# Three V sums, the copy of x and the order of a tail: the handover between two blocks of a decoder kernel

## The chip, the cores and the metric

The kernel runs on one core of a Trainium2 chip. The metric is device time in microseconds, from a few runs; one further execution was taken with the hardware profiler, and all rows below are of that one. Times in rows are microseconds from the start of its span.

## The reference

One decoder layer for 1024 prompt tokens and 8 sample tokens, all in float32, width 1024:

```
h = RMSNorm(x);  P = h @ w_in                      # 1024 x 2816
A = rwkv7(P[:, :1792]);  B = chunk_gmlp(P[:, 1792:])
x = x + concat(A, B) @ w_out                       # "x1"
h = RMSNorm(x);  q = h @ wq;  16 of 16384 experts for each of 8 heads
act = gelu(sum_d U[e] * h) * gate[e]
x = x + sum_e act[e] * V[e]                        # "x2"
x = x + (p @ ple_w) * sigmoid(RMSNorm(x) @ ple_gate_w)   # "x3"
y = RMSNorm(x)
```

Each token has 128 chosen experts (8 heads, 16 each), so 128 rows of U and 128 rows of V, 4 KB each, are fetched from HBM for every token.

## The kernel before

The tokens go in blocks of 128, one token to a partition: eight prompt blocks and one small block of the samples. Three pieces of work for three neighbouring blocks run side by side in one iteration i of `drive` (L422): the *front* of block i (norm, projections, time mixing, output projection, the choice of the experts), the *experts* of block i−1, and the *tail* of block i−2 (x2, the embedding gate, the last norm, the output). `late` chooses the second half of the heads of block i−1 in iteration i, beside its first experts.

The experts are 128 steps, in 32 units of four. POOL issues the gathers: one U row and one V row per token and step, into two rings of eight slots each (`gather_u` L699, `gather_v` L706), and waits there until a slot is free. VectorE does the *dot* of a U row with `peer_x`, the copy of the normed x in PSUM (L1749), one instruction of 1024 elements. After four dots ScalarE takes the GELU of their sums, VectorE multiplies by the gates (`weigh`, L1727), and the unit's four V rows are summed. `PE_SHARE` (L61) says how many of the four TensorE takes, by the unit's number: for each one ScalarE writes a diagonal matrix of the weights (L1280), and TensorE multiplies it with the V row into `acc` (L1047, two halves of two passes each). VectorE takes the others into `accv`, one instruction each (L1742). From unit 26 on TensorE takes all four.

The order of the work on each engine is fixed in the program. Every engine plays the same list of stages between its expert steps. A stage is played after step k as soon as the sum of the weights of the stages ahead of it, times 123, is less than (k + 1) times the sum of all weights:

```
for k in range(HK):
    expert(i, k // UNIT, k % UNIT)
    while done < total and before[done] * SPREAD < (k + 1) * span:
        next(run)
```

So `STAGE_WEIGHTS` (L157) sets which dots stand in front of which stage. With the sum of 3641 for iterations 2 to 7, `t_sum` comes after dot 0, `t_norm` and `t_turn` after dot 1, `t_xT` after dot 2, `gate0` after dot 3, `gate1` after dot 8, `win0` after dot 14.

At the *handover* from one block's experts to the next, `finish` (L1756) weighs the last unit and does VectorE's share of its sums. Then `handoff` (L1670) copies half of the gates and the normed x, and the next iteration begins. `take_sums` (L1683) adds accv to x, waits for TensorE's last V sum and adds `acc` to x in two halves: that is x2.

The tail on the engines: TensorE turns p (`t_pT`), multiplies it with ple's weights into two banks, turns the scaled x, and streams two gate matrices of four weight pieces each. ScalarE takes the square sum and the root of x2 (`rms_root` L1121), copies pT, evacuates ple0 and ple1, scales x into z, and applies the sigmoid to the gates. VectorE takes the reciprocal (L1338), evacuates the turned x with a factor (L1711), and does the gate products (L1718, L1719) and the last norm. SP loads the weights into four slots in the order in which they are used: two of ple, eight of the gates, then the front's. A slot is loaded again once TensorE has signalled it as used, so the third and fourth gate pieces wait for ple's matmuls.

After the eighth block a tail runs alone for block 8, together with the experts of the eight sample tokens (`peer_sample`), and then one for the samples.

Of the kernel before, what the change touches and what calls it, by code (L numbers as in the profile page):

```python
# [31 lines left out]
ACT = mybir.ActivationFunctionType  # L32
AX = mybir.AxisListType

P = 128
# [24 lines left out]

PE_SHARE = {0: 2, 3: 1, 9: 3, 13: 2, 26: 4}  # L61
MOST_PE = max(PE_SHARE.values())
# [88 lines left out]
def stages_of(i, has_tail, has_peer):  # L151
# [5 lines left out]
STAGE_WEIGHTS = {  # L157
    "t_sum": 33, "t_norm": 25, "t_turn": 15, "t_xT": 13, "gate2": 10, "gate": 94, "y_norm": 10, "y": 14, "norm": 12, "norm2": 12,
    "turn": 15, "xT": 14, "win5": 55, "win": 108, "ln_mean": 26, "ln_var": 20, "ln_root": 5, "ln_scale": 30, "shift": 19, "lora": 55,
# [29 lines left out]
def build(nc, a, outs):  # L189
# [14 lines left out]
    with ctx:  # L204
# [217 lines left out]
        def drive(front, tail, late, expert, finish, handoff, peer_sample, eng):  # L422

            def iteration(i, has_tail, has_peer):
                handoff(i)
                names = stages_of(i, has_tail, has_peer)
                run = play(by_turns(*([tail(i)] if has_tail else []), *([late(i - 1)] if has_peer else []), front(i)), names)
                before = [sum(stage_weight(name) for name in names[:k]) for k in range(len(names))]
                span = before[-1] + stage_weight(names[-1])
                total, done = len(names), 0  # L430
                if has_peer:
# [4 lines that stand above are left out]
                            done += 1  # L436
                for _ in run:
                    done += 1
                assert done == total
                if has_peer:  # L440
                    finish(i)
# [4 lines left out]
            iteration(NB, True, True)  # L446
            handoff(NB + 1)
            run = play(tail(NB + 1), TAIL_STAGES)
# [305 lines left out]
        def _(pe):  # L754
# [253 lines left out]
            def tail(i):  # L1008
                j = i - 2
                n = NS if isinstance(i, int) and j == NB else P  # L1010

                yield "t_norm"
                pe.wait_ge(sig("p_loaded"), 16 * j + 16)
                b = take(pe, i, "t_pT")
                settle(pe)
                turn(b[:, 0:n], ptile[0:n, 0:P])
                filled(i, "t_pT", turn(b[:, P:P + n], ptile[0:n, P:2 * P]))
                after_read(pe, i, "t_pT")
                w = [wpiece(pe, i, "ple", k) for k in range(2)]
# [70 lines left out]
        def _(act):  # L1090
# [155 lines left out]
            def tail(i):  # L1246
                j = i - 2
                n = NS if isinstance(i, int) and j == NB else P
                yield "t_norm"
                act.wait_ge(sig("x2_ready"), j + 1)  # L1250
                rms_root("n3", n, 6)
                b = see(act, i, "t_pT")
                has_read(i, "t_pT", fn(loraT[:, 0:2, 0:n], b[:, 0:2 * P].rearrange("p (k t) -> p k t", k=2)[:, :, 0:n], ACT.Copy))
                evac(i, "ple0", uv[0:n, 0:512], 512, n)
                evac(i, "ple1", uv[0:n, 512:1024], 512, n)
                yield "t_turn"
                act.wait_ge(sig("n3_rs"), j + 1)
                fn(z[0:n, :], x[0:n, :], ACT.Copy, scale=st[0:n, 8:9]).then_inc(sig("t_xn_ready"), 1)
                for c in range(2):
                    yield f"gate{c}"  # L1260
                    evac(i, f"gate{c}", xn_gate(c)[0:n, :], WC, n, ACT.Sigmoid)
# [33 lines left out]
        def _(ve):  # L1295
# [374 lines left out]
            def handoff(i):  # L1670

                if not isinstance(i, int) or 0 < i <= NB:
                    v.tensor_copy(pgate[:, 0:HK // 2], gate[:, 0:HK // 2])
                    v.tensor_copy(px[:, :], xn2[:, :]).then_inc(sig("handed"), 1)
# [130 lines left out]
```

## Time and profile before

| | |
|---|---|
| median of 3 runs | 4017.14 us (4015.83 to 4039.15) |
| profiled execution, its own time | 4015.68 us |
| its span | 4013.9 us |
| TensorE busy | 3003.8 us (75%) |
| VectorE (DVE) busy | 2943.2 us (73%) |
| ScalarE (ACT) busy | 867.0 us (22%) |
| GpSimd (POOL) busy | 2167.1 us (54%) |
| DMA | 1399.44 MB, mean 349 GB/s |
| dots (L1749) | 1024, 1215 ns each |
| V sums on TensorE | 592, four passes each (2368) |
| V sums on VectorE (L1742) | 424, 1286 ns each |

Busy shares are of the whole span, which holds stages with different limits. Rows name an instruction by its line, engine, operation, output and inputs. The handovers lie about 445 us apart; the copy of x (L1674) ran eight times, from 280.0 to 3400.6.

### The profile page before, as it was taken

Reading aid. Unit: us, or ns where it says so; the run is one execution under the profiler, and the core shown is the slowest. Engines: PE = TensorE matmul, PEld = TensorE weight load, DVE = VectorE, ACT = ScalarE, POOL = GpSimd, SP = SyncE. Lnnn points to the kernel's source line nnn. Section 1 sums busy time; section 2 is a strip of 40 time slices with the busy share of each in tenths; the row PEclk is TensorE's granted clock in tenths of the full one; section 3 lists DMA queues with packets and bytes.
Section 4 is the critical chain, followed back from the end, with each engine's and each line's share of the span. In section 5 each row is a group of like instructions: output and inputs, shape, how many; then the busy total and the mean of one; then the engine's idle time right before and its main releaser. Section 6 shows DMA issues by size and latency. Waiting matters only on the chain. (4 is left out here: it accounts for less than half of the span.)

```text
span 4013.9 us, 39400 instructions
## 1 busy us (share of the span) xinstructions
PE 3003.8 (75%) x11794; PEld 1696.7 (42%) x11794; DVE 2943.2 (73%) x6405; ACT 867.0 (22%) x1753; POOL 2167.1 (54%) x2142
## 2 busy tenths in 40 slices
PE   6757788778777787778776887778777888753775
PEld 3743455235542455336532455236533555211431
DVE  1458886788569886788579876888579876888582
ACT  1111311322122312321121212231122211220112
POOL 1016665567446764567456654567456654465440
PEclk9878899889999899989999899989999899976688
DMA  5069999999999999999999999999999999998975
GB/s 165 18 226 387 363 371 381 390 390 386 349 341 415 375 379 386 377 388 364 368 368 416 366 374 359 381 396 369 356 371 416 357 376 363 370 356 299 360 278 196
DMA packets 453858, 1399.44 MB, mean 349 GB/s; under 512 B 44129, under 2 KB 55681, under 8 KB 453650
## 3 DMA queue, kind: packets, MB, share of 16 engines
q0 software_dynamic: 297216, 1082.26, 69.6%
q1 hardware_dynamic: 156434, 314.66, 21.2%
q8 instruction: 99, 1.62, 0.2%
q14 instruction: 109, 0.89, 0.1%
HBM read 1386.84 MB, written 9.93 MB: 348 GB/s over the span
## 5 line engine op out<-in xcount | busy, mean ns | idle before, releaser
L704 POOL DMA_INDIRECT uring<-in_peer_u_dram,eidx x1024 | 1059.8, 1035 | 1073.6 <-DVE ph L1749 539.7
L1047 PE MATMUL peer_acc<-vring,dg 128*128 128x512 f32 x2368 | 1230.5, 665 | 334.0 <-ACT dg L1095 318.0
L716 POOL DMA_INDIRECT vring<-in_peer_v_dram,eidx x1024 | 1071.5, 1046 | 673.1 <-PE peer_acc L1047 370.4
L1749 DVE CUSTOM_DVE_ANT_0 uring<-uring,peer_x 128x1024 f32<-128x1024 f32 x1024 | 1232.8, 1215 | 57.0 <-DMA uring<-in_peer_u_dram,eidx 33.0
L1047 PEld LDWEIGHTS peer_acc<-vring,dg 128*128 128x128 f32 x2368 | 477.4, 213 | 934.7 <-issue 531.6
L799 PE MATMUL bank<-wbuf,xT 128*128 128x512 f32 (+3 forms) x1440 | 662.8, 604 | 188.9 <-DMA wbuf<-in_w_in_dram 127.5
L1742 DVE SCALAR_TENSOR_TENSOR accv<-vring,pact,accv 128x1024 f32<-128x1024 f32 x424 | 545.4, 1286 | 47.1 <-issue 44.1
L799 PEld LDWEIGHTS bank<-wbuf,xT 128*128 128x128 f32 (+1 forms) x1440 | 256.2, 186 | 580.1 <-issue 277.1
L904 PE MATMUL bank<-xT,wbuf 128*128 128x128 f32 (+1 forms) x2304 | 291.2, 283 | 64.4 <-DMA wbuf<-in_peer_wq_dram 61.7
L904 PEld LDWEIGHTS bank<-xT,wbuf 128*128 128x128 f32 x2304 | 282.7, 202 | 89.2 <-DMA wbuf<-in_peer_wq_dram 74.4
L1095 ACT ACTIVATE dg<-ident,pact 128x128 f32<-128x128 f32 x592 | 200.5, 392 | 488.0 <-DVE pact L1730 474.4
L1095 ACT ACT_TABLE_LOAD x212 | 272.0, 1283 | 19.5 <-DMA z<-in_x_prompt_dram 13.6
L1095 ACT ACTIVATE pg<-ph 128x4 f32<-128x4 f32 x257 | 52.4, 204 | 778.7 <-DVE ph L1749 761.4
L760 PE MATMUL bank<-ident,z 128*128 128x128 f32 (+1 forms) x288 | 51.0, 335 | 193.9 <-ACT z L1095 109.2
L1576 DVE MAX8 sv<-feat 128x8 f32<-128x128 f32 (+1 forms) x144 | 41.8, 290 | 145.4 <-ACT feat L1095 140.5
L760 PEld LDWEIGHTS bank<-ident,z 128*128 128x128 f32 (+1 forms) x288 | 41.6, 179 | 221.9 <-issue 221.9
L1730 DVE TENSOR_TENSOR pact<-pg,pgate 128x4 f32<-128x4 f32 x256 | 40.8, 160 | 111.0 <-ACT pg L1095 110.2
L1095 ACT ACTIVATE xm<-bank 128x512 f32<-128x512 f32 (+1 forms) x36 | 19.9, 553 | 418.4 <-PE bank L904 418.4
L1478 DVE TENSOR_TENSOR x<-bank,x 128x512 f32<-128x512 f32 (+1 forms) x18 | 12.4, 691 | 112.1 <-PE bank L799 112.1
L1749 DVE DVE_READ_ACCUMULATOR2_ANT ph<- 128x1 f32 x1024 | 84.0, 82 | 0.0
L1095 ACT ACTIVATE uv<-bank 128x512 f32<-128x512 f32 (+4 forms) x61 | 31.4, 527 | 236.0 <-PE bank L799 184.9
L1024 PE MATMUL bank<-wbuf,loraT 128*128 128x512 f32 (+1 forms) x72 | 48.9, 843 | 39.5 <-ACT loraT L1095 39.5
(295 smaller groups left out, 3168.7 us busy)
## 6 DMA issues: line engine op xcount, KB each, us to landing
wbuf<-in_w_in_dram SPq DMA_DIRECT2D x198, 512.0 KB, 11.8
wbuf<-in_peer_wq_dram SPq DMA_DIRECT2D x144, 512.0 KB, 9.0
wbuf<-in_w_out_dram SPq DMA_DIRECT2D x72, 512.0 KB, 8.4
wbuf<-in_ple_gate_w_dram SPq DMA_DIRECT2D x72, 512.0 KB, 6.8
uring<-in_peer_u_dram,eidx POOLq DMA_INDIRECT x1024, 7.1
vring<-in_peer_v_dram,eidx POOLq DMA_INDIRECT x1024, 7.1
wbuf<-in_ple_w_dram SPq DMA_DIRECT2D x18, 512.0 KB, 11.4
ms<-in_shift_mu_dram SPq DMA_DIRECT2D x9, 896.0 KB, 11.5
```

The costliest lines, as they stand in the source:

```text
L704: gp.indirect_dma_start(uring[:, s, :], None, peer_u, expert_rows(n, j)).then_inc(sig(f"u{s}_full"), 16)
L716: gp.indirect_dma_start(vring[:, s, :], None, peer_v, expert_rows(n, j)).then_inc(sig(f"v{s}_full"), 16)
L760: return nc.tensor.transpose(out, in_, ident[0:n, 0:n])
L799: last = mm(b[0:n, 0:width(name)], xT[:, k, 0:n], w[:, j, :], start=(k == 0), stop=(k == KT - 1))
L904: last = mm(b[:, c * P:c * P + n], w[:, j, c * P:(c + 1) * P], xT[:, k, 0:n], start=(k == 0 and c == 0), stop=(k == KT - 1 and c == 3))
L1024: last = mm(b[0:n, :], loraT[:, k, 0:n], w[k][0][:, c * 512:(c + 1) * 512], start=(k == 0), stop=(k == 1))
L1047: last = mm(acc[c][:, :], dg[:, n % 2, at, :], vring[:, s, c * 512:(c + 1) * 512], start=(n + at == 0), stop=(n == UNITS - 1 and j == pe_e ...
L1095: return nc.scalar.activation(out, in_, f, **kw)
L1576: link(v.max(val[:, 0:8], s))
L1730: tt(pact[:, n % 2, :], pg[:, n % 2, :], pgate[:, n * UNIT:(n + 1) * UNIT], ALU.mult).then_inc(sig("act_ready"), 1)
L1742: ins = stt(accv[:, :], vring[:, s, :], act_j, accv[:, :], ALU.mult, ALU.add)
L1749: v.tensor_tensor_reduce(out=uring[:, s, :], in0=uring[:, s, :], in1=px[:, :], scale=1.0, scalar=0.0, op0=ALU.mult, op1=ALU.add, accum_out ...
```

## The change

- Unit 31 gives TensorE one V sum (row 2 of the four) and VectorE three, where TensorE had all four.
- `handoff` of the next block is called at the end of an iteration ahead of `finish`, not at the start of the next one. So on VectorE the copies of the gates and of x stand ahead of the last weighing and of VectorE's V sums of the last unit. A wait for all dots of the block is added ahead of the copies.
- Three stage weights rise: `t_sum` 33 to 60, `t_norm` 25 to 40, `t_turn` 15 to 50. The sum for iterations 2 to 7 becomes 3718, and by the rule above `t_sum` comes after dot 0, `t_norm` after dot 1, `t_turn` after dot 3, `t_xT` after dot 4, `gate0` after dot 5, `gate1` after dot 10, `win0` after dot 16; from `wout0` (after dot 97) on nothing moves by more than one dot.
- TensorE turns p in `t_sum`, ahead of `t_norm`; ScalarE copies pT in `t_sum`, ahead of its wait for x2. ScalarE evacuates ple0 and ple1 in `t_xT`, behind the scaled x, where they stood ahead of it.

```diff
--- before.py
+++ after.py
@@ -58,7 +58,7 @@
 SPREAD = 123
 SHIFT_COLS = [slice(c, min(c + 512, PA)) for c in range(0, PA, 512)]
 
-PE_SHARE = {0: 2, 3: 1, 9: 3, 13: 2, 26: 4}
+PE_SHARE = {0: 2, 3: 1, 9: 3, 13: 2, 26: 4, 31: 1}
 MOST_PE = max(PE_SHARE.values())
 RMS_EPS, LN_EPS, GN_EPS = 1e-6, 1e-5, 64e-5
 NEG = -3.0e38
@@ -155,7 +155,7 @@
 
 
 STAGE_WEIGHTS = {
-    "t_sum": 33, "t_norm": 25, "t_turn": 15, "t_xT": 13, "gate2": 10, "gate": 94, "y_norm": 10, "y": 14, "norm": 12, "norm2": 12,
+    "t_sum": 60, "t_norm": 40, "t_turn": 50, "t_xT": 13, "gate2": 10, "gate": 94, "y_norm": 10, "y": 14, "norm": 12, "norm2": 12,
     "turn": 15, "xT": 14, "win5": 55, "win": 108, "ln_mean": 26, "ln_var": 20, "ln_root": 5, "ln_scale": 30, "shift": 19, "lora": 55,
     "lora_add": 22, "kk": 34, "gmlp": 36, "key": 26, "bonus": 38, "kk_norm": 30, "cum": 18, "hats": 26, "masked_v": 28,
     "h_turn": 42, "h_products": 32, "h_TT": 38, "h_TI": 42, "h_merge": 48, "h_update": 18, "h_update5": 8, "h_solve": 28,
@@ -422,7 +422,6 @@
         def drive(front, tail, late, expert, finish, handoff, peer_sample, eng):
 
             def iteration(i, has_tail, has_peer):
-                handoff(i)
                 names = stages_of(i, has_tail, has_peer)
                 run = play(by_turns(*([tail(i)] if has_tail else []), *([late(i - 1)] if has_peer else []), front(i)), names)
                 before = [sum(stage_weight(name) for name in names[:k]) for k in range(len(names))]
@@ -437,6 +436,7 @@
                 for _ in run:
                     done += 1
                 assert done == total
+                handoff(i + 1)
                 if has_peer:
                     finish(i)
             iteration(0, False, False)
@@ -444,7 +444,6 @@
             for i in range(2, NB):
                 iteration(i, True, True)
             iteration(NB, True, True)
-            handoff(NB + 1)
             run = play(tail(NB + 1), TAIL_STAGES)
             for name in TAIL_STAGES:
 
@@ -1009,12 +1008,13 @@
                 j = i - 2
                 n = NS if isinstance(i, int) and j == NB else P
 
-                yield "t_norm"
+                yield "t_sum"
                 pe.wait_ge(sig("p_loaded"), 16 * j + 16)
                 b = take(pe, i, "t_pT")
                 settle(pe)
                 turn(b[:, 0:n], ptile[0:n, 0:P])
                 filled(i, "t_pT", turn(b[:, P:P + n], ptile[0:n, P:2 * P]))
+                yield "t_norm"
                 after_read(pe, i, "t_pT")
                 w = [wpiece(pe, i, "ple", k) for k in range(2)]
                 for c in range(2):
@@ -1246,16 +1246,18 @@
             def tail(i):
                 j = i - 2
                 n = NS if isinstance(i, int) and j == NB else P
+                yield "t_sum"
+                b = see(act, i, "t_pT")
+                has_read(i, "t_pT", fn(loraT[:, 0:2, 0:n], b[:, 0:2 * P].rearrange("p (k t) -> p k t", k=2)[:, :, 0:n], ACT.Copy))
                 yield "t_norm"
                 act.wait_ge(sig("x2_ready"), j + 1)
                 rms_root("n3", n, 6)
-                b = see(act, i, "t_pT")
-                has_read(i, "t_pT", fn(loraT[:, 0:2, 0:n], b[:, 0:2 * P].rearrange("p (k t) -> p k t", k=2)[:, :, 0:n], ACT.Copy))
-                evac(i, "ple0", uv[0:n, 0:512], 512, n)
-                evac(i, "ple1", uv[0:n, 512:1024], 512, n)
                 yield "t_turn"
                 act.wait_ge(sig("n3_rs"), j + 1)
                 fn(z[0:n, :], x[0:n, :], ACT.Copy, scale=st[0:n, 8:9]).then_inc(sig("t_xn_ready"), 1)
+                yield "t_xT"
+                evac(i, "ple0", uv[0:n, 0:512], 512, n)
+                evac(i, "ple1", uv[0:n, 512:1024], 512, n)
                 for c in range(2):
                     yield f"gate{c}"
                     evac(i, f"gate{c}", xn_gate(c)[0:n, :], WC, n, ACT.Sigmoid)
@@ -1670,6 +1672,7 @@
             def handoff(i):
 
                 if not isinstance(i, int) or 0 < i <= NB:
+                    wait_pos(ve, sig("u_used"), (i - 1) * HK)
                     v.tensor_copy(pgate[:, 0:HK // 2], gate[:, 0:HK // 2])
                     v.tensor_copy(px[:, :], xn2[:, :]).then_inc(sig("handed"), 1)
                     ve.wait_ge(sig("handed"), i)
```

## Rows read from the trace of the kernel before

**Rows 1.** The page: busy share of the 16 DMA engines in 40 slices of the span, in tenths.
```profile
DMA  5069999999999999999999999999999999998975
```

**Rows 2.** Windows behind the third handover: busy time by engine, TensorE's clock, DMA share, GB/s.
```profile
1180.00:1190.00 10.00, 5.37 (x8) 2.03 (x8) 2.52 (x5) 4.91 (x8) 3.74 (x4) 0.83 0.64 214
1190.00:1200.00 10.00, 8.17 (x24) 3.81 (x24) 8.64 (x27) 3.43 (x5) 3.06 (x4) 1.00 0.90 313
1200.00:1210.00 10.00, 8.85 (x20) 3.72 (x21) 9.31 (x43) 4.89 (x9) 7.16 (x8) 1.00 0.99 380
1210.00:1220.00 10.00, 5.68 (x12) 2.11 (x12) 9.83 (x21) 4.06 (x6) 5.41 (x5) 1.00 1.03 415
```

**Rows 3.** Timeline, VectorE, third handover: start, length, instruction, [idle before it <- releaser].
```profile
1164.94 0.16 DVE L1730 TENSOR_TENSOR pact<-pg,pgate 128x4 f32<-128x4 f32 x1 [0.27 <-ACT pg L1095]
...
1165.26 1.22 DVE L1674 COPY peer_x<-z 128x1024 f32<-128x1024 f32 x1
...
1168.70 1.22 DVE L1692 TENSOR_TENSOR x<-x,accv 128x1024 f32<-128x1024 f32 x1
...
1178.42 1.29 DVE L1695 TENSOR_TENSOR x<-peer_acc,x 128x512 f32<-128x512 f32 x2 [8.50 <-PE peer_acc L1047]
...
1180.15 1.22 DVE L1749 CUSTOM_DVE_ANT_0 uring<-uring,peer_x 128x1024 f32<-128x1024 f32 x1 [0.44 <-DVE x L1695]
...
1182.75 0.16 DVE L1338 RECIPROCAL st<-st 128x1 f32<-128x1 f32 x1 [1.37 <-ACT st L1095]
...
1191.08 1.29 DVE L1711 TENSOR_TENSOR xT<-bank,vecs 128x512 f32<-128x512 f32 x2 [7.05 <-PE bank L760]
```

**Rows 4.** Timeline, TensorE (PE, weight loads PEld) and ScalarE (ACT), same handover.
```profile
1162.62 15.70 PE L1047 MATMUL peer_acc<-vring,dg 128*128 128x512 f32 x32 [4.53 <-ACT dg L1095]
...
1172.14 0.19 PEld L1047 LDWEIGHTS peer_acc<-vring,dg 128*128 128x128 f32 x1 [0.24 <-issue]
...
1181.13 1.28 ACT L1095 ACT_TABLE_LOAD   x1
...
1183.24 5.37 PE L1024 MATMUL bank<-wbuf,loraT 128*128 128x512 f32 x8 [4.70 <-ACT loraT L1095]
...
1189.14 1.14 ACT L1095 ACTIVATE z<-x,st 128x1024 f32<-128x1024 f32 x1
```

**Rows 5.** Timeline, POOL's gathers and SP's loads (SPq), same handover.
```profile
1160.14 0.93 POOL L716 DMA_INDIRECT vring<-in_peer_v_dram,eidx  x1 [0.30 <-DVE ph L1749]
...
1168.84 1.89 POOL L716 DMA_INDIRECT vring<-in_peer_v_dram,eidx  x1 [0.31 <-issue]
...
1182.19 0.94 POOL L704 DMA_INDIRECT uring<-in_peer_u_dram,eidx  x1 [5.25 <-DVE ph L1749]
...
1188.73 0.89 SPq L390 DMA_DIRECT2D wbuf<-in_ple_gate_w_dram  x2
```

**Rows 6.** The page: a V sum on VectorE (busy, mean ns); V gathers, us to landing.
```profile
L1742 DVE SCALAR_TENSOR_TENSOR accv<-vring,pact,accv 128x1024 f32<-128x1024 f32 x424 | 545.4, 1286 | 47.1 <-issue 44.1
...
vring<-in_peer_v_dram,eidx POOLq DMA_INDIRECT x1024, 7.1
```

**Rows 7.** Waits over the whole span: who waited for whom, us in total, times, longest.
```profile
DVE x L1695 <- PE peer_acc L1047: 63.3, 8, 10.0
...
DVE uring L1749 <- DMA uring<-in_peer_u_dram,eidx: 33.0, 30, 5.8
```

**Rows 8.** Timeline, last handover: POOL, VectorE, TensorE.
```profile
3901.48 0.93 POOL L716 DMA_INDIRECT vring<-in_peer_v_dram,eidx  x1 [0.30 <-issue]
...
3913.51 1.29 DVE L1695 TENSOR_TENSOR x<-peer_acc,x 128x512 f32<-128x512 f32 x2 [9.98 <-PE peer_acc L1047]
...
3927.37 7.11 PE L799 MATMUL bank<-wbuf,xT 128*128 128x512 f32 x16 [0.99 <-DVE xT L1711]
...
3945.23 5.74 PE L799 MATMUL bank<-wbuf,xT 128*128 128x512 f32 x8 [10.75 <-DMA wbuf<-in_ple_gate_w_dram]
```

## The prediction

> **What bounds the kernel now.** The page comes first. No engine is full over the span: VectorE is busy for 73% of it and TensorE for 75%, while the DMA line stands at nine tenths or more in nearly every slice [rows 1]. So the transfers set the pace on average, and what can be won lies in stretches where they thin out. The windows around the third handover show one: 214 GB/s in the ten microseconds from 1180, 313 and 380 in the next two, and 415 from 1210 on [rows 2]. With 415 as the full rate, the lost time there is 10 × (1 − 214/415) + 10 × (1 − 313/415) + 10 × (1 − 380/415) = 4.8 + 2.5 + 0.8 = 8.1 us.
>
> VectorE's timeline says why [rows 3]. It weighs the last unit at 1164.94, copies x, does one dot, adds accv into x until 1169.92, and then waits 8.50 us for TensorE. The two half-adds close x2 at 1179.71. After a dot it waits 1.37 us for the root and after another 7.05 us for the transposed x. On TensorE [rows 4] one row holds the last two units together: 32 passes, eight V sums, from 1162.62 to 1178.32. ple starts only at 1183.24, and ScalarE scales x at 1189.14, behind both evacuations of ple. POOL then has no free U slot: its gather at 1182.19 had been held 5.25 us by VectorE's dots [rows 5]. That hole is a consequence of VectorE's stop. The wait view gives 63.3 us in 8 handovers for the first stop alone [rows 7], so the handovers are alike.
>
> **The change, part by part,** on this handover's clock (block 2 to 3).
>
> *Three V sums move.* TensorE drops 12 of the 32 passes. Each takes 0.19 + 0.24 = 0.43 us at the full clock [rows 4], so it ends 12 × 0.43 = 5.2 us sooner, at 1173.1. ScalarE drops three diagonals, off the path. VectorE gains three sums of 1.286 us [rows 6], 3.9 us. They lie in its 8.50 us wait.
>
> *x is copied ahead of the last weighing.* 0.20 + 1.22 us move from behind the weighing to in front of it; nothing is added. The copy covers the GELU. Weighing and the last diagonal come 1.4 us later, at 1166.4, which costs nothing while TensorE is on unit 30: its 16 passes run until 1173.1 − 4 × 0.43 = 1171.4. The new wait, on all dots of the block, holds the copy and, behind it, the weighing and the sums; the last dot is the instruction before it, so it costs its own latency. VectorE's order: weighing 1166.4, sums to 1170.3, dot to 1171.5, accv into x to 1172.8. TensorE at 1173.1 still comes last, by 0.3 us. The half-adds end at 1173.2 + 1.29 = 1174.5, against 1179.7: 5.2 us. If the sums' rows land late, VectorE comes last instead: the third sum starts at 1169.0, its gather left POOL at 1161.07, and the median landing is 7.1 us [rows 5, 6]. That is 0.8 us to spare; 2 us more of landing would cost about 1 us.
>
> *pT and ple come forward.* The transpose of p and ScalarE's copy of it no longer wait for x2. They follow TensorE's last sum, and ple (5.37 us) runs about 1174.3 to 1179.7 beside the norm; before, it ended at 1188.6. Its two weight slots come free 9 us sooner, so SP's next two gate loads, issued at 1188.73 [rows 5], go out near 1180. That queue moves in the same order. Ple's banks are held longer; nobody needs them before the shift stage.
>
> *The scaled x goes ahead of ple's evacuations.* These two move behind it and hide under the gate's matmuls.
>
> *The stage weights.* Summing the weights (3641 before, 3718 after) puts the root's reciprocal after dot 3 instead of dot 1, the transposed x after dot 4 instead of 2, the first gate after 5 instead of 3. The end of the block stays where it was. From x2 at 1174.5 the root takes 3.0 us, as it did (1179.71 to 1182.75), to 1177.5. Dots 1 to 3 take 0.44 + 3 × 1.2 and end at 1178.6, so the reciprocal loses 1.1 us to them. The first GELU of the new block now stands ahead of the scaled x on ScalarE: it waits for dot 3, its table load takes 1.28 us [rows 4] and ends by 1178.8. So x is scaled from 1179.0 to 1180.2, TensorE is free since 1179.7, and VectorE takes the transposed x 0.8 us later, as before (1190.28 to 1191.08), at 1181.0 against 1191.08. That is 10.1 us earlier with two more dots (2.4 us) done: a lead of 12.5 us for VectorE. TensorE's first sum of the new block now stands in front of the first gate and takes back 2 to 3 us of the gate's lead.
>
> *POOL.* Dot 1 now ends near 1176.2, before POOL comes for that slot at 1176.9, so the 5.25 us hold goes. Against that, the gather at 1168.84 took 1.89 us under the add of accv into x, against 0.94 for the others [rows 5], so the new sums may stretch gathers: nothing at the least, 3 × 0.95 = 2.9 us a handover at the most. The Trainium skill (GPSIMD Engine Reference, section 8, Key points) says that POOL shares its SBUF interfaces with VectorE and contends with VectorE instructions that have two SBUF inputs, which a V sum has. By that rule the upper end would hold at every handover and 7 × 2.9 = 20 us would be given back; the trace agrees with the rule on the one gather at 1168.84. I take 0.4, near the lower end: of the gathers shown only the one under a two-input add was long, and gathers run ahead of the dots there.
>
> *What becomes of the lead.* Bounds per handover: 12.5 us if VectorE paces the rest of the block, nothing if the transfers do and the hole only moves. I take the refilled hole: the 4.8 us whose cause goes, and half of the 3.3 after 1190, where the rings refill: 6.5, less 0.4 for POOL: 6.1. Seven handovers stand inside the steady run: 43 us.
>
> *The last handover* [rows 8]. x2 closes at 3914.8. TensorE's end would come 5.2 us sooner, but the last V rows left POOL only at 3902.4. With the median landing of 7.1 us the third sum runs from 3909.5 to 3910.8, the adds end at 3913.3, and x2 gains 1.5 us; with a landing under 5 us it gains some 4. As ple no longer stands in the way, the root, the scaling, the turn and the evacuation of x follow in 3.0 + 0.2 + 1.1 + 0.8 + 1.3 = 6.4 us, and the gate starts at 3919.7 at the latest against 3927.37. The second gate waited 10.75 us for weights that stand behind the sample's rows in SP's queue; that queue moves forward with it. 7.7 us, and 1.5 (a fifth of it, as an estimate) from the sample's own tail, which has the same order with 8 tokens and no dots: 9, between 4 and 13.
>
> Sum: 43 + 9 = 52. The profiled execution took 4015.7 us (span 4013.9 and 1.8 around it): 3963.7. The median of the runs shown is 1.5 above it: **3965**.
>
> **The rivals.** *The transfers take it back.* From 1210 on the rate is 415 GB/s [rows 2]. If the lead only lengthens later waits for weights and leaves holes there, the last handover alone counts: 4017 − 9 = 4008. For it: DMA slices that are full nearly everywhere [rows 1]. Against: the hole is a real loss of transfer time, and its cause goes.
>
> *VectorE paces the block.* It then keeps the whole 12.5 us: 7 × 12.5 + 9 = 96.5, so 3921. For it: VectorE waited for U rows only 33.0 us in the whole span [rows 7]. Against: it works under a full DMA line there.
>
> *Slower: the dots put ahead of the root run on the transfers' clock.* A dot needs 1.05 MB of U and V rows, 2.5 us at 415 GB/s. If dots 2 and 3 wait for rows, the root and everything behind it starts 2 × 2.5 us later, and the three sums add 3.9: 8.9 × 7 − 9 = 53 us, so 4070. It decides where a U row of unit 0 lands after x2. The first dot after x2 started 0.44 us behind it [rows 3], which speaks against.
>
> **How the numbers follow.** The forecast (3940 to 3985) 0.56, the transfers' rival 0.25, VectorE's 0.12, the slower one 0.07. The range takes in the bounds of both neighbours: 3920 to 4009. A measurement of this kernel can tell about 1% from no change, here 3977. The forecast's part below it is about 0.48; with VectorE's case, faster 0.60. Within 1%: the forecast's upper end, the transfers' case and a little of the slower, 0.34. Slower 0.06.
>
> **What would show it.** VectorE's wait before the half-adds falls from 8.5 to under 1 us, and that before the transposed x from 7 to under 1.5; ple's matmuls end before x is scaled; POOL's 5.25 us hold goes; the rate in the 20 us behind x2 is above 380 GB/s. If all of it holds and the time stays, the transfers' rival is right; later waits for weights would then have grown. A wait for U rows before dots 2 or 3 shows the slower one; a third sum starting well after 1169 on this clock shows late rows.

## The result: a third to a half of the forecast

The changed kernel took 4001.15 us (median of 18 runs, 3975.86 to 4017.15); the kernel before, run beside it, took 4022.99. The ratio is 0.9943, with a 95% interval of 0.9925 to 0.996: some 23 us faster. The forecast was 3965 against 4017.14, a ratio of 0.987. So the direction came true and the size did not.

**The handover does what was forecast.** VectorE's timeline of the changed kernel, third handover; the columns are those of [rows 3]:

```profile
1168.56 0.20 DVE L1676 COPY pgate<-gate 128x64 f32<-128x64 f32 x1
...
1169.92 0.16 DVE L1733 TENSOR_TENSOR pact<-pg,pgate 128x4 f32<-128x4 f32 x1
1170.12 4.13 DVE L1745 SCALAR_TENSOR_TENSOR accv<-vring,pact,accv 128x1024 f32<-128x1024 f32 x3
...
1177.12 1.29 DVE L1698 TENSOR_TENSOR x<-peer_acc,x 128x512 f32<-128x512 f32 x2 [0.37 <-PE peer_acc L1047]
...
1182.28 0.16 DVE L1340 RECIPROCAL st<-st 128x1 f32<-128x1 f32 x1
...
1184.78 1.29 DVE L1714 TENSOR_TENSOR xT<-bank,vecs 128x512 f32<-128x512 f32 x2 [1.14 <-PE bank L759]
```

The first instruction behind the block's last dot starts at 1168.56, against 1164.94 in [rows 3]. Taking off these 3.62 us puts both on one clock. (By the start of the last dot it would be 3.86; the 0.24 us between them change no reading below.) The wait for TensorE's sum is 0.37 us instead of 8.50, and that for the transposed x 1.14 instead of 7.05. The transposed x is taken at 1181.2, against 1191.08 before and 1181.0 in the forecast.

TensorE, ScalarE, POOL and SP there:

```profile
1166.47 10.55 PE L1047 MATMUL peer_acc<-vring,dg 128*128 128x512 f32 x20 [3.98 <-ACT dg L1095]
...
1177.90 3.67 PE L1024 MATMUL bank<-wbuf,loraT 128*128 128x512 f32 x8 [0.67 <-ACT loraT L1095]
```
```profile
1182.84 1.13 ACT L1095 ACTIVATE z<-x,st 128x1024 f32<-128x1024 f32 x1
```
```profile
1170.74 1.48 POOL L703 DMA_INDIRECT uring<-in_peer_u_dram,eidx  x1 [0.31 <-issue]
1172.52 1.12 POOL L703 DMA_INDIRECT uring<-in_peer_u_dram,eidx  x1 [0.30 <-issue]
1173.95 1.11 POOL L715 DMA_INDIRECT vring<-in_peer_v_dram,eidx  x1 [0.30 <-issue]
```
```profile
1181.70 0.89 SPq L390 DMA_DIRECT2D wbuf<-in_ple_gate_w_dram  x2
```

TensorE's row has 20 passes left of 32 [rows 4]. ple is done at 1181.57, before x is scaled. The gate loads go out 10.6 us sooner on the common clock than at 1188.73 [rows 5]. No gather in the 20 us behind the copy is held. The windows of [rows 2], read 3 us later to match, show the hole filled (columns: length, busy time and instructions of TensorE, its weight loads, VectorE, ScalarE and POOL, then granted clock, DMA share, GB/s). In the 20 us right behind x2 the rate is 397 GB/s, where the prediction asked for more than 380:

```profile
1183.00:1193.00 10.00, 8.88 (x23) 4.40 (x24) 8.58 (x27) 3.80 (x6) 7.56 (x9) 0.83 1.03 408
1193.00:1203.00 10.00, 7.88 (x18) 2.95 (x16) 8.01 (x26) 6.68 (x10) 7.87 (x8) 1.00 1.03 416
```

**Yet the steady blocks keep less than half of it.** From the first copy of x to the eighth, seven blocks, the profile shows 3120.8 us, and 3120.6 in the kernel before. Behind the eighth copy 613.3 us became 604.3. This holds for one pair of executions, 5.7 us apart where the medians lie 22 apart: a second execution of the kernel after (e1 below) has 3096.9 and 608.0 us. So where the 22 us lie cannot be read from one profile; what both executions show is that more than half of the 9 to 10 us that each handover gives is lost again within its block. A large part of it goes 280 to 320 us behind the copy, in the recurrence's last products: SR (products with the recurrent state ST), dS (the update of ST) and Y (the outputs), each for two halves of the heads and, SR and dS, in two rounds. One window of 35 us, from 285 us behind the third copy (the block after the handover above), in the kernel before:

```profile
1450.26:1485.26 35.00, 28.95 (x215) 22.26 (x213) 25.89 (x49) 6.22 (x13) 18.04 (x19) 0.99 0.89 343
```

The same in the kernel after:

```profile
1453.67:1488.67 35.00, 33.24 (x191) 27.07 (x189) 19.34 (x37) 2.14 (x5) 15.14 (x16) 0.71 0.79 299
```

The third pair of numbers is VectorE: 19.34 us of work where 25.89 were done. TensorE is busier, at a granted clock of 0.71 instead of 0.99, and the DMA rate falls to 299 GB/s, so a new hole has opened later. VectorE's timeline in that stretch of the kernel after names what it waits for, SR (`sm` in the first half, `wbuf` in the second) and Y (`feat`):

```profile
1456.74 0.41 DVE L1660 TENSOR_TENSOR sm<-bank,sm 64x256 f32<-64x256 f32 x1 [4.14 <-PE bank L985]
...
1481.43 0.42 DVE L1669 TENSOR_TENSOR feat<-bank,wbuf 128x256 f32<-128x256 f32 x1 [4.38 <-PE bank L1004]
```

The wait view over five blocks (third to eighth copy; us in total, times, longest), in the kernel before:

```profile
DVE wbuf L1658 <- PE bank L986: 13.4, 10, 2.0
...
DVE sm L1658 <- PE bank L986: 12.7, 5, 2.5
...
DVE feat L1667 <- PE bank L1005: 10.9, 10, 2.0
...
DVE ST L1662 <- PE bank L996: 2.8, 10, 0.3
```

and in the kernel after:

```profile
DVE sm L1660 <- PE bank L985: 26.8, 10, 4.1
DVE feat L1669 <- PE bank L1004: 24.9, 8, 4.4
...
DVE wbuf L1660 <- PE bank L985: 11.3, 10, 1.4
...
DVE ST L1664 <- PE bank L995: 6.0, 5, 1.5
```

The four rows sum to 39.8 us before and 69.0 after: 29.2 in five blocks, 5.8 a block, 41 in seven. This sum of four rows is the *recurrence waits* below. In the second execution it is 75.0.

### The profile page after: what moved, and what is told of

The parts are those of the page before. It is cut to its first block, busy times and chain, and to the rows that moved or that the text cites. A ratio compares the mean times of both kernels' runs of the same rounds, so it can differ in the third digit from the quotient of the medians.

```text
span 4008.2 us, 39196 instructions
## 1 busy us (share of the span) xinstructions
PE 2989.5 (75%) x11698; PEld 1711.5 (43%) x11698; DVE 2973.8 (74%) x6429; ACT 866.3 (22%) x1735; POOL 2184.8 (55%) x2142
## 4 chain that ended last, share of the span: by engine, by line
PE 34%; DVE 28%; DMA 23%; issue 8%; ACT 5%; PEld 2%; POOL 1%; SPq 0%; DVEq 0%; ACTq 0%; PEldq 0%; POOLq 0%
PE peer_acc L1047 10%; DMA wbuf<-in_w_in_dram 8%; DVE uring L1752 7%; PE bank L798 6%; DMA wbuf<-in_peer_wq_dram 5%; DVE accv L1745 3%; DMA wbuf<-in_w_out_dram 3%; PE bank L903 3%; DMA wbuf<-in_ple_gate_w_dram 3%; DMA vring<-in_peer_v_dram,eidx 2%; PE bank L759 2%; PE bank L966 2%; PE bank L964 1%; ACT L1095 1%; PE bank L940 1%
## 5 line engine op out<-in xcount | busy, mean ns | idle before, releaser
L703 POOL DMA_INDIRECT uring<-in_peer_u_dram,eidx x1024 | 1072.1, 1047 | 990.2 <-issue 533.2
L1047 PE MATMUL peer_acc<-vring,dg 128*128 128x512 f32 x2272 | 1197.6, 671 | 312.6 <-ACT dg L1095 288.8
L798 PE MATMUL bank<-wbuf,xT 128*128 128x512 f32 (+3 forms) x1440 | 673.8, 609 | 256.4 <-DMA wbuf<-in_w_in_dram 168.1
L1047 PEld LDWEIGHTS peer_acc<-vring,dg 128*128 128x128 f32 x2272 | 464.6, 216 | 890.2 <-issue 537.4
L1745 DVE SCALAR_TENSOR_TENSOR accv<-vring,pact,accv 128x1024 f32<-128x1024 f32 x448 | 575.6, 1285 | 61.9 <-issue 43.7
L1095 ACT ACTIVATE feat<-bank 128x512 f32<-128x512 f32 (+1 forms) x79 | 46.9, 594 | 212.2 <-PE bank L798 154.0
L759 PE MATMUL bank<-ident,feat 128*64 128x128 f32 x256 | 45.7, 338 | 62.1 <-ACT ft L1095 32.8
## 6 DMA issues: line engine op xcount, KB each, us to landing
wbuf<-in_ple_gate_w_dram SPq DMA_DIRECT2D x72, 512.0 KB, 10.6
```

Of the source, the lines that this page charges most:

```text
L703: gp.indirect_dma_start(uring[:, s, :], None, peer_u, expert_rows(n, j)).then_inc(sig(f"u{s}_full"), 16)
L759: return nc.tensor.transpose(out, in_, ident[0:n, 0:n])
L798: last = mm(b[0:n, 0:width(name)], xT[:, k, 0:n], w[:, j, :], start=(k == 0), stop=(k == KT - 1))
L1047: last = mm(acc[c][:, :], dg[:, n % 2, at, :], vring[:, s, c * 512:(c + 1) * 512], start=(n + at == 0), stop=(n == UNITS - 1 and j == pe_e ...
L1095: return nc.scalar.activation(out, in_, f, **kw)
L1745: ins = stt(accv[:, :], vring[:, s, :], act_j, accv[:, :], ALU.mult, ALU.add)
```

## The experiments

Three theories were put up. **A**: the new stage weights lift the sum from 3641 to 3718 and so shift every later stage by one or two dots, and some of these stages fit worse there. **B**: the transfers take the lead back whatever the order. **C**: TensorE's lower clock in that stretch is the cause. All ratios below are against the kernel before, run on the same chip beside the kernel tried.

### The whole change, and its weights alone

**e1_after_again**: the kernel after, unchanged, once more.

> The changed kernel unchanged, for a second profile. In the first, VectorE's lead behind the handover (transposed x 9.7 us earlier, two more dots done) was gone 340 us behind the copy of x, and the granted TensorE clock in the 20 us from 300 behind the copy was 0.67 on average against 0.99 before. If that dip belongs to the kernel, it stands at the same place here in at least four of six blocks; if it is chance, it is elsewhere or gone, and the time differs by some 10 us with it. Time 3990 to 4015 either way.

One run: 3977.78 us, at the fast end of the 18 runs of the kernel after. The granted clock 300 to 320 us behind the copy was 0.65 (mean of six blocks; 0.67 in the first profile, 0.99 before), so the dip belongs to the kernel and not to one execution.

**e2_old_weights**: the change with the weights of before.

```
-    "t_sum": 60, "t_norm": 40, "t_turn": 50,
+    "t_sum": 33, "t_norm": 25, "t_turn": 15,
```

> The changed kernel with the three stage weights of before (33, 25, 15). Theory A (stage order: the new weights shift every later stage by one or two dots against the units of four, and VectorE waits more in the solve, state and output stages 280 to 340 us behind the copy): those waits fall back to before's 12 us a block and the lead stays, 30 to 50 us faster than before. Theory B (transfers take the lead back, wherever the stages lie): within 10 us of the changed kernel. Theory C (TensorE's lower clock in that stretch takes it back): the time goes with the clock there, about 5 us a block.

3957.31 us, ratio 0.9844 [0.9808, 0.9881]. The recurrence waits are 39.8 us again, and the clock at 300 to 320 us is 0.92.

**e3_weights_only**: the kernel before with the new weights and nothing else.

```
-    "t_sum": 33, "t_norm": 25, "t_turn": 15,
+    "t_sum": 60, "t_norm": 40, "t_turn": 50,
```

> The kernel before with the three new stage weights alone. A: slower than before by 15 to 40 us, with the longer waits 280 to 340 us behind the copy. B: within 5 us of before; the two dots move into VectorE's waits at the handover (2.4 us a block at most). C: the time goes with the clock in that stretch.

4068.63 us, ratio 1.01 [1.0069, 1.0131]. Alone too the weights cost 1%, about 40 us. The recurrence waits are 81.1 us, and the clock at 300 to 320 us is 0.69.

**e4_rest_aligned**: the new weights, made up for at the gates, so that the sum is 3641 again and all from `win0` on stands after the same dots as before.

```
-    ... "gate2": 10, "gate": 94, ...
+    ... "gate2": 9, "gate": 56, ...
```

> The changed kernel with the weight of each gate lowered from 94 to 56 and that of the last gate stage from 10 to 9, so that the sum is again 3641 and every stage from the first window on comes after the same dot as before; the handover is as changed. A: the lead of some 10 us stays through the block, 40 us or more faster than before. B: within 10 us of the changed kernel. C: by the clock in that stretch.

3964.19 us, ratio 0.9856 [0.9828, 0.9883]. The recurrence waits are 39.8 us and the clock is 0.97. So the new places in the tail cost nothing that these runs can tell; what costs is that the rest of the block moves with them. B falls as the cause of what the weights cost, since e2 and e4 keep their gain with the same transfers. The transfers still take a part: in e2 the lead of VectorE falls from 10.0 us at dot 30 to 5.3 at dot 50, and TensorE waits for V rows in the five blocks,

```profile
PE peer_acc L1047 <- DMA vring<-in_peer_v_dram,eidx: 29.3, 15, 3.8
```

where the kernel before has no such wait. A stands, and C is open, because the low clock went with the shift in all four.

### Clock or place

**e5_dense**: the kernel after with wide products put into the stretch, ahead of each wait of SR1, dS0 and dS1 (the taking of the PSUM bank moves ahead of these waits with them, in SR0 too).

```
+                    if q == 1:
+                        mm(b[:, :], ident[:, :], m_level[:, 0:4, :].rearrange("p a b -> p (a b)"), start=True, stop=True)
+                    pe.wait_ge(sig(f"ST{g}_ready"), 2 * i + q + 1)
...
+                    mm(b[:, :], ident[:, :], m_level[:, 0:4, :].rearrange("p a b -> p (a b)"), start=True, stop=True)
+                    after_read(pe, i, f"SR{g}{q}")
```

> The kernel after, with six further 128x512 matmuls a block on TensorE (identity by a constant tile, overwritten by the products that follow) ahead of the waits of SR1, dS0 and dS1 of both halves, 280 to 320 us behind the copy, where its granted clock had fallen from 0.99 to 0.67. They cost 6 x 0.25 to 0.5 us of TensorE a block, in which it waits anyway, so 0 to 0.3% if they change nothing else. Theory C (the lower clock in that stretch is the cause, its denser work brings it back): granted clock at 300 to 320 us behind the copy 0.9 or more, VectorE's waits for SR and Y back to those of the kernel before, ratio 0.980 to 0.988 against the kernel before. Theory A (the later stages stand one or two dots off the units of four, and the clock is only a companion): ratio 0.993 to 0.998 whatever the clock does. If the clock stays near 0.67, the run tells nothing on C.

4025.67 us, ratio 0.9997 [0.9976, 1.0018], above what either theory gave. The clock at 300 to 320 us rose to 1.00, but the recurrence waits grew to 87.7 us. Within them the wait for Y fell from 24.9 to 14.2 us, and those for SR and ST grew. The window that answers to the two above:

```profile
1451.89:1486.89 35.00, 34.31 (x208) 23.06 (x206) 16.67 (x36) 1.49 (x4) 15.07 (x16) 0.90 0.75 278
```

VectorE does still less (16.67 us) at a higher clock. The matmuls cost something of their own: in this window the six take 1.02 to 2.08 us of TensorE each, 8.5 together, where 0.25 to 0.5 each were expected. The control has to show what that does to the time.

**e11_dense_old**: the same matmuls in the change with old weights (e2).

> Control for the run with six further 128x512 matmuls a block: the same matmuls in the change with old weights, where the granted clock at 300 to 320 us is 0.92 without them. If their own cost is what ate a gain by the clock in the kernel after (0.9943 to 0.9997 there), they cost about 0.5% here too or more: ratio 0.988 to 0.993. If the clock was worth nothing and the matmuls cost only where they fall on waiting products, the ratio stays within 0.3% of 0.9844: 0.982 to 0.987.

4003.8 us, ratio 0.9961 [0.994, 0.9983]. They cost 1.2% there, more than the 0.9% at most that was expected, and 0.5% in the kernel after. So they are no clean probe: at full clock in both, old weights are still ahead by 0.36%, and the recurrence waits are 70.0 against 87.7 us, but the cost of the matmuls is in both. By their total time they do not say what the clock's share is.

**e6_solve_aligned**: the new weights, made up for at the merges, so that the stages from the solve on stand as before, and those from `win` to the merges still one to three dots late.

```
-    ... "h_merge": 48, ...
+    ... "h_merge": 40.3, ...
```

> The kernel after with the weight of the twelve merge stages lowered from 48 to 40.3, so that the sum of the weights is 3641 again: the stages from the solve on (280 us behind the copy and later) stand after the same dots as in the kernel before, to one dot, while all from the first gate product to the third merge stay one to three dots later, as in the kernel after. If the cost sits at 280 to 340 us alone (theory A as far as it named that stretch, and theory C): ratio 0.982 to 0.988, granted clock at 300 to 320 us 0.9 or more. If it comes from the shifted w_in products, recurrence inputs or merges: ratio 0.992 to 1.000.

3971.1 us, ratio 0.9856 [0.9833, 0.9878]. The recurrence waits are 32.0 us. The late projections and merges cost nothing in the end, and the cost is behind the merges.

**e9_late_solve**: e2, with the two solves, SR, dS and Y at the dots of the kernel after. By the rule of the weights the second half's last update and the group norm's first stage move by a dot with them; the expectation has all other stages in place.

```
-    ... "h_update5": 8, ... "gn_mean": 20, ...
+    ... "h_update5": 18, ... "gn_mean": 0, ...
```

> The change with the old weights (3957.31 us, ratio 0.9844 in its own run) and one shift alone: the two solves, the products SR and dS and the outputs Y of both halves stand after the dots at which the kernel after has them (most of them one dot later), by 10 more on the weight ahead of them for each half and 20 less on the first stage of the group norm; every other stage stays. If the dots of these twelve stages are what the new weights cost (theory A, narrowed): ratio 0.990 to 0.997, with VectorE's waits for SR and Y as in the kernel after and the granted clock low at 300 to 320 us behind the copy. If the cost lies in the group norm, the solve's neighbours or everything together: 0.983 to 0.988.

3975.67 us, ratio 0.9901 [0.987, 0.9933], against 0.9844 [0.9808, 0.9881]: twelve stages, eight of them one dot later, and the two beside them cost 0.57%, about 23 us, little more than the intervals together allow. Its wait view over five blocks:

```profile
DVE sm L1660 <- PE bank L985: 33.6, 10, 4.6
...
DVE wbuf L1660 <- PE bank L985: 13.0, 10, 1.7
DVE feat L1669 <- PE bank L1004: 9.4, 5, 1.9
...
DVE ST L1664 <- PE bank L995: 3.5, 5, 0.7
```

59.5 us instead of 39.8: 3.9 a block, 28 in seven. The clock at 300 to 320 us is 0.92, as in e2, though the expectation had it low. TensorE's timeline shows what one dot changes. With old weights, at one block's first SR:

```profile
1890.53 1.10 PE L983 MATMUL bank<-ST,wbuf 64*128 64x64 f32 x8
1891.47 1.05 PE L985 MATMUL bank<-ST,ft 64*128 64x64 f32 x8
1892.45 1.98 PE L1047 MATMUL peer_acc<-vring,dg 128*128 128x512 f32 x4
1894.37 1.10 PE L983 MATMUL bank<-ST,wbuf 64*128 64x64 f32 x8
1895.31 1.05 PE L985 MATMUL bank<-ST,x 64*128 64x64 f32 x8
```

and with the twelve stages late:

```profile
1888.04 1.98 PE L1047 MATMUL peer_acc<-vring,dg 128*128 128x512 f32 x4
1889.95 1.10 PE L983 MATMUL bank<-ST,wbuf 64*128 64x64 f32 x8
1890.90 1.05 PE L985 MATMUL bank<-ST,ft 64*128 64x64 f32 x8
1891.79 1.05 PE L983 MATMUL bank<-ST,wbuf 64*128 64x64 f32 x8
1892.68 1.72 PE L985 MATMUL bank<-ST,x 64*128 64x64 f32 x8
```

With old weights the first half's SR stands ahead of a V sum (L1047, four passes, 1.98 us) and the second half's behind it, with a dot for VectorE in between. One dot later both stand behind the V sum. VectorE's timeline of the late kernel shows a wait of 4.52 us where the old weights have 2.55:

```profile
1892.06 0.42 DVE L1660 TENSOR_TENSOR sm<-bank,sm 64x256 f32<-64x256 f32 x1 [4.52 <-PE bank L985]
```

The order is not all that changed there. From 1892 to 1900 the granted clock of e9 is 0.61 and 0.54 in two stretches of 4 us, where e2 has 1.00. From dot 84 to dot 98 e9 takes 2.6 to 2.8 us longer than the kernel before in five of six blocks, and 1.1 in the one in which the clock was low for a shorter time. So most of this price comes with the clock too; at most some 1.1 us a block is the order's own.

**e10_early_solve**: the mirror, the kernel after with SR, dS and Y moved back to the dots of before (the group norm's first stage moves back with them).

```
-    ... "h_update5": 8, ... "gn_mean": 20, ...
+    ... "h_update5": 0, ... "gn_mean": 36, ...
```

> The mirror: the kernel after with its new weights, and only SR, dS and Y of both halves moved back to the dots at which the kernel before has them (8 less on the weight ahead of each half's solve, 16 more on the first stage of the group norm; the solves themselves stay a dot late). Theory A, narrowed: ratio 0.982 to 0.988. Otherwise 0.992 to 0.998, as the kernel after.

3959.5 us, ratio 0.9857 [0.9833, 0.9882]: of these ten stages five move, by one dot each (the first half's first SR stays a dot late), and with the group norm's first stage that brings back 0.86%, about 35 us: nearly all that was missing against e2. Its recurrence waits sum to 50.0 us, and its window is back at 26.20 us of work for VectorE, at a granted clock of 0.85:

```profile
1448.27:1483.27 35.00, 24.90 (x190) 20.33 (x188) 26.20 (x50) 3.38 (x8) 18.96 (x19) 0.85 0.89 343
```

At 300 to 320 us the clock is 0.87 here with the gain back, 0.92 in e9 with a loss, and in e8 0.80 with the full gain. So the time does not follow the clock of that stretch. But the stretch holds more than the products that VectorE waits for, and this does not yet speak against C. The Y products by themselves do settle it. Their rows, the same product in the third copy's block, in the kernel before and in the kernel after:

```profile
1474.50 0.39 PE L1004 MATMUL bank<-wbuf,z 128*128 128x64 f32 x2
```
```profile
1479.05 0.63 PE L1003 MATMUL bank<-wbuf,z 128*128 128x64 f32 x2
```

TensorE is never idle there in the kernel after, at a granted clock of 0.50, its lower level; VectorE has little left to do, POOL's gathers stop, and the DMA rate falls to 22 GB/s:

```profile
1468.67:1473.67 5.00, 5.00 (x25) 4.88 (x25) 2.92 (x5) 0.00 (x0) 2.13 (x2) 0.50 0.88 326
1473.67:1478.67 5.00, 5.00 (x32) 4.77 (x31) 1.26 (x3) 0.00 (x0) 0.00 (x0) 0.50 0.45 148
1478.67:1483.67 5.00, 5.00 (x16) 3.63 (x16) 2.06 (x4) 0.00 (x0) 0.00 (x0) 0.50 0.12 22
```

From VectorE's last read of SR to its last read of Y, block by block (second to seventh copy), with the clock over the Y products:

| kernel | us | clock |
|---|---|---|
| before, e2, e4, e6, e7, e8, e9, e10, e12 | 7.8 in every block | 1.00 |
| after | 13.8, 13.8, 14.0, 7.8, 13.8, 7.8 | 0.50, and 1.00 where it took 7.8 |
| e1 (the same kernel) | 13.9, 13.8, 7.8, 13.9, 13.8, 13.8 | the same |
| e3 weights only | 7.8, 14.0, 13.8, 13.9, 13.9, 13.9 | the same |

The kernel after itself has both: where the clock stayed up, the block loses nothing there; where it fell, it loses 6.0 us. Over six blocks that is 4.0 us a block in the first execution and 5.0 in the second, so 28 to 35 us in seven blocks, as an estimate, of the 40 between 0.9943 and 0.9844. So A and C are not rivals but two ends of one chain: the shifted places bring the clock down (in 14 of 18 blocks of the three executions with all new places, in none of the 54 of the nine other kernels in the table), and the slow Y products cost the time. In e5 the Y products ran at full clock, and this stretch took 9.8 us with the wide products in it; but the way from the last merge to the last SR took 25.5 us instead of 20.1, more than the clock gave.

The lead of VectorE through a block shows where each kernel loses it. Each value is the start of that row behind the copy of x, as a mean of six blocks (second to eighth copy), less the same in the kernel before, in us; negative is earlier:

| row | after | e2 old weights | e9 late solve | e10 early solve |
|---|---|---|---|---|
| transposed x, L1714 | −9.1 | −10.3 | −10.2 | −9.1 |
| last norm's y | −4.6 | −10.3 | −10.1 | −4.7 |
| last merge | −5.5 | −4.6 | −3.5 | −6.3 |
| first half's last SR | −4.5 | −4.6 | 0.0 | −6.5 |
| second half's last SR | −5.5 | −4.6 | −1.1 | −6.2 |
| last Y | −1.5 | −4.6 | −1.1 | −6.2 |
| last wout | +0.5 | −4.2 | +1.7 | −4.9 |
| next copy | −1.3 | −6.4 | −1.7 | −7.6 |

At the last merge all four have 3.5 to 6.3 us. From there to the last Y the kernel after loses 4.0 us and e9 2.4, while e2 and e10 lose next to nothing. The kernel after loses its 4.0 behind the second half's last SR, where the Y products run; e9 has lost its 2.4 by then. (A stage that stands a dot later has one more dot done ahead of it, so the rows at the merge and at the first half's SR are a little better than they look for the kernels with late places; the rows from the second half's SR on stand after the same dots in all.) The later gates of the kernel after cost it 4.5 us in the tail, but at the last merge it is no worse than e2. Two executions differ, too: in e1 the kernel after has −7.4 at the last merge, −2.4 at the last Y and −4.0 at the next copy.

### What the other parts are worth

**e7_share_only**: the kernel before with the new table of shares alone.

```
-PE_SHARE = {0: 2, 3: 1, 9: 3, 13: 2, 26: 4}
+PE_SHARE = {0: 2, 3: 1, 9: 3, 13: 2, 26: 4, 31: 1}
```

> The kernel before with 31: 1 in the table of shares alone: three of the last four V sums on VectorE, nothing else. By the sum of the prediction the half-adds start about 5 us sooner and VectorE has 0.5 us more of sums a block; the old order of the tail (ple ahead of the scaled x) holds the front 5.3 us as before, and the two dots between the half-adds and xT stay, so most of the lead is waited away again: ratio 0.994 to 1.000. If the share is what carries the gain of the whole change: 0.984 to 0.990.

3999.74 us, ratio 0.9928 [0.9901, 0.9954], between the two values expected.

**e8_old_copy**: old weights, share and tail order, the copy of x where it was (`handoff(i)` at the head of the iteration, without the new wait).

> The share and the new order of the tail with the old weights, but the copy of x (and of the gates) at the head of the next block, behind the last gate product, as in the kernel before. Against it stands the run with old weights and the copy moved (3957.31 us, ratio 0.9844). The prediction costed the moved copy at nothing by itself, since VectorE waits there for TensorE's sum: expected ratio 0.983 to 0.988. If the copy is what starts the sums early: 0.990 to 1.000, with 1.5 to 2 us later half-adds in each handover.

3964.83 us, ratio 0.9836 [0.9811, 0.9862], against 0.9844 with the copy moved: the move is worth nothing, as costed.

**e12_old_tail**: old weights, share and copy moved, and the tail in the order of before (pT and ple's evacuations ahead of the scaled x, behind the root).

> The share and the moved copy with the old weights, but ScalarE's and TensorE's order in the tail as before: pT and both ple evacuations ahead of the scaled x, and the half-adds' root behind them. By the runs so far the share alone gives 0.9928 and share with tail order 0.9836; if the parts add, this run gives 0.990 to 0.996, and the tail order is worth 0.8% with the share done. If the copy instead of the tail's order frees the front: 0.982 to 0.988.

3988.9 us, ratio 0.9937 [0.9914, 0.996], against 0.9844: with the share done, the order of the tail is worth 0.9%. So share 0.7, copy 0, tail 0.9, and the weights against them about −1.

The change with the weights of before (e2, or with the copy left alone e8) is 1.6% faster than the kernel before, where the change as made is 0.6% faster; e4, e6 and e10 (0.9856 and 0.9857) lie within the noise of it.

## Why the prediction was wrong

**The step that failed** is the one on the stage weights: "The end of the block stays where it was." The sentence is true of the stages from `wout0` on (dot 97 in both), but everything between the tail and there was put at nothing with it, without a reason. The weights were costed at the handover alone: 1.1 us for the reciprocal behind dots 1 to 3, and 2 to 3 us of the gate's lead. The sums stood in that very paragraph, 3641 and 3718. Every stage's place is the sum ahead of it, set against the whole, so the 77 more moved nearly everything up to the group norm: `win0` from dot 14 to 16, the first half's SR from 88 to 89, its Y from 92 to 93. What the runs show in its place: +1.0% by itself (e3), −1.0% when taken out of the change (0.9943 to 0.9844), and 0.86% of it by five stages of the recurrence and the one behind them moved one dot (e10). The trace shows the way: with the new places TensorE's clock falls to 0.50 over the Y products in most blocks, and the stretch up to the last Y takes 13.8 us instead of 7.8. The prediction had no term for the clock.

**The terms of the handover held.** On the common clock TensorE's sum ended at 1173.4 (forecast 1173.1), the half-adds at 1174.8 (1174.5), the reciprocal came at 1178.7 (1178.6), the scaled x at 1179.2 (1179.0), the transposed x at 1181.2 (1181.0). ple took 3.67 us instead of the 5.37 taken over from [rows 4], off the path. The last handover and tail, forecast at 9 (4 to 13), gave 9.0 us behind the eighth copy in this execution and 5.3 in e1, and its parts divide otherwise, so the 9.0 is partly luck: x2 gained 0.1 us of the 1.5 forecast (514.05 us behind the eighth copy, 514.19 before), since the third V sum waited 3.87 us for its row, and the gate starts 7.3 us behind x2 (6.4 in the forecast, 12.6 before). TensorE still waits for the second gate's weights there, less than the 10.75 us of [rows 8]:

```profile
3925.25 9.11 PE L798 MATMUL bank<-wbuf,xT 128*128 128x512 f32 x16 [0.83 <-DVE xT L1714]
3943.29 3.49 PE L798 MATMUL bank<-wbuf,xT 128*128 128x512 f32 x4 [8.93 <-DMA wbuf<-in_ple_gate_w_dram]
```

**The lead that is kept** was set at 6.1 us a handover, by the hole refilled. With the weights out of the way it is 6.4 at the next copy in e2, but 4.0 to 7.6 in e4, e6, e8 and e10, and the ratios are 0.9836 to 0.9857, against 0.987 in the forecast. So the size fits the change without its new weights. That is partly luck: the sum got there by a refilled hole, and no run tests that reckoning. In e2 the handover gives 10.3 us, and half of it goes at dots 30 to 50, with the waits for V rows shown above.

**POOL.** The gathers under the three sums (the third only under the end of the last) took 1.48, 1.12 and 1.11 us where those beside them take 0.94: 0.9 us on this handover, where 0.4 was taken and 2.9 was the upper end. By the Trainium skill (GPSIMD Engine Reference, section 8, Key points) POOL contends with VectorE instructions that have two SBUF inputs. The trace agrees that gathers under such sums are longer, by 0.2 to 0.5 us each here and not by 0.95.

**The rivals.** The transfers' rival gave 4008 and came nearer to the time, for a wrong reason, and the prediction's own test would have named it: "If all of it holds and the time stays, the transfers' rival is right; later waits for weights would then have grown." It would have misled: they had grown. TensorE's wait for w_in's pieces over five blocks was 80.1 us before and, in the kernel after,

```profile
PE bank L798 <- DMA wbuf<-in_w_in_dram: 111.2, 62, 3.4
```

But in e10, with the full gain:

```profile
PE bank L798 <- DMA wbuf<-in_w_in_dram: 107.6, 61, 3.4
```

So the grown wait does not stand against the gain. The transfers do have a share in e2, as its V rows show, but not in what the weights cost. Neither VectorE's case nor the slower one showed; dots 2 and 3 behind x2 followed one another without a wait for rows.

**What stays open**: why the clock falls over the Y products in 14 of 18 blocks with the new places and not in the other four. In e9 solves, SR, dS and Y stand where the kernel after has them and the Y products keep the full clock, so these places alone do not bring it down; e10 shows that moving five of them back is enough to keep it up. How much of e9's own loss is the order and not the clock is bounded by one block only.

## What to carry to other kernels

Where one list of weights spreads work over a loop, an edit of one entry moves every entry behind it. Work out the places of all stages before and after, and either make up for the difference next to it so that the sum stays, or cost every move. The same small products in a fixed order on TensorE can cost more after a slip of one step, here 13.8 us instead of 7.8 with the clock at its lower level, though their own work has not changed. Read the granted clock over the very products that are waited for, block by block, before a low clock is ruled in or out: over a fixed stretch of 20 us it did not follow the time, over the products it did. And a wait that has grown in the trace is no cause until a run shows the time come back with it.

## What was not expected of the hardware

In the kernel after, the granted clock of TensorE 300 to 320 us behind the copy fell from 0.99 to 0.67 (mean of six blocks), in one block to 0.57, that is for much of the stretch to its lower level, 1.2 of 2.4 GHz. It did so while TensorE was busy nearly throughout (33.24 of 35 us in the window above), with the recurrence's 64-column products standing behind one another and fewer V sums among them. From 1468.67 to 1483.67 it was busy for 5.00 of 5.00 us in each window and had 0.50. In e9's rows above, the eight passes of L985 took 1.72 us in one row and 1.05 in the other. Six wide matmuls a block brought the granted clock at 300 to 320 us back to 1.00. So a busy engine was no sign of a full clock here.
